# A hybrid decoder layer on 8 cores: the normalised tiles of the first stage transposed by DMA in SBUF

## The edit

The transposes on TensorE, their bank and both copies go away. In their place SyncE issues a DMA with `transpose=True` from `xn` to `hT`, both in SBUF, for each tile, in the same queue as the loads of x. TensorE waits for that DMA before it reads the tile of `hT`, and VectorE waits for it before it writes `xn` again.

```diff
@@ bank_plan
     for j in range(NSTEP):
-        if j < NT:
-            take(("T", j), [6 + j % 2])
         for hv in v_step(j):
@@ semaphores
+        d_hT = [sem(f"d_hT{i}") for i in range(3)]
-        pe_T = sem("pe_T")
-        act_hT = sem("act_hT")
-        dve_hT = sem("dve_hT")
@@ wait_hT
-            te.wait_ge(dve_hT if t % 2 else act_hT, t // 2 + 1)
+            te.wait_ge(d_hT[t % 3], 16 * (t // 3 + 1))
@@ tensor_engine
-            def transposes(t):
-                n = rows(t)
-                b = BANKS[("T", t)][0]
-                wait_empty(te, ("T", t))
-                te.wait_ge(dve_xn, t + 1)
-                for k in range(KC):
-                    i = te.transpose(bankT(b)[:, k, 0:n], xn(t)[0:n, k * 128:(k + 1) * 128], ident[0:n, 0:n])
-                i.then_inc(pe_T, 1)
             for j in range(NSTEP):
-                if j < NT:
-                    transposes(j)
                 for half, t in v_step(j):
                     v_half(half, t)
@@ scalar_engine
-                if j < NT and j % 2 == 0:
-                    copy_hT(j)
@@ vector_engine, norm_x
                 if t >= 3:
-                    ve.wait_ge(pe_T, t - 2)
+                    ve.wait_ge(d_hT[t % 3], 16 * (t // 3))
...
-                if j < NT and j % 2:
-                    copy_hT(j)
@@ sync_engine
+            def transpose_x(t):
+                n = rows(t)
+                sp.wait_ge(dve_xn, t + 1)
+                sp.dma_start(out=hT[:, :, t * 128:t * 128 + n], in_=xn(t)[0:n, :], transpose=True).then_inc(d_hT[t % 3], 16)
+
             load_x(0)
             sp.dma_start(out=npre, in_=norm_pre.broadcast_to([128, D])).then_inc(d_npre, 16)
             load_x(1)
             sp.wait_ge(d_r[1], 16)
             load_x(2)
             sp.dma_start(out=nsg, in_=sg_norm.broadcast_to([128, D])).then_inc(d_nsg, 16)
+            transpose_x(0)
             sp.wait_ge(d_r[3], 16)
-            for t in range(3, NT):
+            load_x(3)
+            for t in range(4, NT):
+                if t > 4:
+                    transpose_x(t - 4)
                 load_x(t)
+            for t in range(NT - 4, NT):
+                transpose_x(t)
```

More of the change, by code:

```diff
@@ L380, in wait_empty @@
                     te.wait_ge(dve_nv, V_NO[old[1:]] + 1)
-                elif old[0] == "T":
-                    wait_hT(te, old[1])
                 else:
@@ L643, in square_x @@
                     accum_out=smalls[0:n, sx(t):sx(t) + 1])._wait_ge(d_x[t % 4], 16 * (t // 4 + 1)).then_inc(act_ssx, 1)
[L645 to L648, removed]
             def square_v(half, t):
```

## The computation

```python
def rms_norm(x, g):
    xf = x.astype(jnp.float32)
    var = jnp.mean(xf * xf, axis=-1, keepdims=True)
    return (xf * lax.rsqrt(var + EPS) * g.astype(jnp.float32)).astype(x.dtype)

h = rms_norm(x, norm_pre)                      # x: tokens x 1024
proj = h @ w_in                                # 1024 x 5120
u, v, g_sg, x_lru, g_lru = jnp.split(proj, [...], axis=-1)
z = rms_norm(v.reshape(B, T, 4, 256), sg_norm.reshape(4, 256))
... # spatial gating of z, RG-LRU of x_lru, merge, output projection, embedding gate
```

## Where the time went without the edit

| | |
|---|---|
| time, median of 3 runs | 764.64 us (lowest 763.83) |
| time of the profiled execution | 762.51 us |
| its span, slowest core | 761.2 us (cores: 758.6 to 761.2) |
| TensorE busy | 710.3 us, 93% |
| VectorE, ScalarE, GpSimd busy | 57%, 49%, 14% |
| granted TensorE clock, mean of a core | 0.995 to 0.999 |
| chain that ended last | TensorE 74%, ScalarE 9%, VectorE 9%, DMA 3% |

### One profiled run, no edit

How to read it: one execution, slowest core, us unless ns; L and a number is a source line. 1 busy time by engine, 2 the same in 40 slices (tenths; PEclk the granted TensorE clock), 3 DMA queues, 4 the chain that set the end, 5 groups by cost and what they waited for, 6 DMA issues and landing times.

```text
span 761.2 us, 10569 instructions; the slowest of 8 cores (758.6 to 761.2 us)
## 1 busy us (share of the span) xinstructions
PE 710.3 (93%) x4006; PEld 339.3 (45%) x4006; DVE 437.3 (57%) x581; ACT 371.8 (49%) x554; POOL 106.4 (14%) x165
## 2 busy tenths in 40 slices
PE   0599999999999999999999999999999899999995
PEld 0244444444444444444444444444444344444442
DVE  3578674678696968769773331331331356655664
ACT  1577545958677785867763112112112044544442
POOL 3667430010101001010111001001001010000000
PEclk9999999999999999999999999999999999999999
DMA  8866143321303031230336313113113804443322
GB/s 188 209 177 149 18 75 50 56 31 27 56 0 56 1 56 17 40 56 1 56 58 147 63 28 55 30 29 54 30 28 75 174 28 136 117 135 112 111 96 70
DMA packets 21044, 55.11 MB, mean 72 GB/s; under 512 B 2626, under 2 KB 2946, under 8 KB 20612
## 3 DMA queue, kind: packets, MB, share of 16 engines
q0 software_dynamic: 12240, 25.20, 21.5%
q1 hardware_dynamic: 8096, 28.59, 12.3%
q10 hardware_dynamic: 660, 0.65, 0.3%
HBM read 69.92 MB, written 9.72 MB: 105 GB/s over the span
## 4 chain that ended last, share of the span: by engine, by line
PE 74%; ACT 9%; DVE 9%; issue 4%; DMA 3%; POOL 0%; DVEq 0%; ACTq 0%; POOLq 0%; SPq 0%
PE psA L427 44%; PE psA L564 8%; PE psA L592 8%; PE psA L414 6%; DVE mg L947 5%; ACT mg L683 2%; ACT S L696 2%; PE psA L435 2%; PE psA L458 2%; PE psA L611 2%; DMA ring<-wst 2%; ACT mg L682 1%; DVE mg L964 1%; ACT L696 1%; ACT S L701 1%
## 5 line engine op out<-in xcount | busy, mean ns | idle before, releaser
L427 PE MATMUL psA<-hT,ring 128*128 128x512 bf16 x1536 | 339.4, 379 | 9.3 <-DVE mg L964 9.0
L427 PEld LDWEIGHTS psA<-hT,ring 128*128 128x128 bf16 x1536 | 148.3, 98 | 185.1 <-issue 10.9
L1131 POOL DMA_DIRECT2D ring<-wst x80 | 43.0, 546 | 413.1 <-PE psA L468 231.4
L1026 DVE SCALAR_TENSOR_TENSOR S<-S,psA 128x1024 f32<-128x1024 f32 x16 | 19.5, 1221 | 110.3 <-PE psA L427 110.3
L1135 POOL TENSOR_TENSOR smalls<-smalls,nhalf 128x2 f32<-128x2 f32 (+2 forms) x68 | 56.7, 838 | 184.2 <-DVE smalls L1070 144.0
L947 DVE SCALAR_TENSOR_TENSOR mg<-mg,pv 128x1024 f32<-128x1024 f32 x48 | 61.7, 1285 | 27.4 <-ACT mg L683 26.0
L768 ACT ACTIVATE S<-psA,hb 128x1024 f32<-128x1024 f32 x16 | 17.8, 1115 | 117.5 <-PE psA L427 116.9
L564 PE MATMUL psA<-ring,mg 128*128 128x512 bf16 (+1 forms) x272 | 63.0, 387 | 3.5 <-issue 3.4
L592 PE MATMUL psA<-hT,zy 128*128 128x512 bf16 (+1 forms) x272 | 64.3, 379 | 0.0
L414 PE MATMUL psA<-ring,hT 128*128 128x512 bf16 (+1 forms) x272 | 63.3, 385 | 0.3 <-DVE hT L874 0.2
L427 PE MATMUL psA<-zy,ring 128*128 128x512 bf16 x256 | 56.6, 379 | 0.0
(11 more groups left out here) (128 smaller groups left out, 847.0 us busy)
## 6 DMA issues: line engine op xcount, KB each, us to landing
ring<-wst POOLq DMA_DIRECT2D x80, 256.0 KB, 6.1
ylru<-xin SPq DMA_DIRECT2D x16, 512.0 KB, 5.2
hT<-xin SPq DMA_DIRECT2D x16, 512.0 KB, 5.4
yout<-ylru SPq DMA_DIRECT2D x16, 512.0 KB, 4.0
hT<-wpg POOLq DMA_DIRECT2D x2, 1024.0 KB, 19.4
S<-pin POOLq DMA_DIRECT2D x1, 1056.0 KB, 10.8
ylru<-norm_pre SPq DMA_DIRECT2D x1, 512.0 KB, 7.3
ylru<-sg_norm SPq DMA_DIRECT2D x1, 512.0 KB, 9.5
```

Of the source, the lines that this page charges most:

```text
L427: m = mm(psA[:, BANKS[key][h], :], lhsT=ring[:, i % NRING, k, :], rhs=src[:, k, c0:c0 + 512], start=(k == 0), stop=(k == KC - 1))
L1026: stt(out=ta(v), in0=ta(v), scalar=1.0, in1=pair(("bA", v)), op0=ALU.add, op1=ALU.mult)._wait_ge(pe_bA, v + 1).then_inc(dve_t1, 1)
L1131: ge.dma_start(out=ring[:, i % NRING].rearrange("p k n -> p (k n)"), in_=wst[i]).then_inc(d_r[i % NRING], 16)
```

## Expected

DMA was taken to bound the first stage: 60 + 42 us at a share of 0.9 ends at about 114 us, plus some 11 us of TensorE work, near 125 in place of 100: 25 us slower, 790 us, between 756 and 880.

## On the chip

Run time went up by 1.8%.

The changed kernel takes 778.67 us (median of 4 runs, 777.51 to 779.83), the kernel before 764.64 us (median of 3, 763.83 to 766.82): a ratio of 1.0177, with a 95% interval of 1.0142 to 1.0213. It is slower by 13.5 us or so, and the interval reaches over 2%. Some executions of any of these kernels fall into a slower state, in which the cores of one die show a lower clock (one of the kernel before took 895.05 us): they are left out of all times and ratios here, and of a trace that fell into it only the other die is read.

What follows compares the result with a forecast made beforehand.

Steps and rivals of the forecast that it cites:

- The mechanism: First 100 us: 17 DMA transposes in the x queue add 42 us to 60 us of DMA work, lengthening the stage.
- the 25 that were forecast: First stage: ends near 125 us in place of 100, 25 us slower, giving 790 us.
- each transpose waits behind a load of x in its queue and delays the next one: Queue that loads x: 17 added DMA transposes of 256 KB each share it, each waiting behind a load and delaying the next.
- The gain: First stage, TensorE: of 10.9 us of removed transposes only those after 40 us are on the path; 5 us, at most 10.9.
- the case in which the kernel gets no slower: First stage: tiles take 0.9 us, 15 us in all, fit idle DMA time; TensorE keeps the 5 us; about 760 us.
- 2.5 us in the middle: DMA transpose of one tile: the middle of 0.9 and 4.1 us of all 16 engines, 42 us for 17 tiles.
- the upper bound: DMA transpose of one tile: rows moved in 1,024 pieces of 256 bytes at no less than 64 ns each, 4.1 us.
- 60 + 42 at a share of 0.9 ends at about 114 us, and six half tiles of TensorE work, some 11 us, follow: First stage's end: existing plus added DMA work, then TensorE work after the last transpose; ends near 125 us, not 100.
- The ceiling of 0.9: First stage: DMA share at which the 60 + 42 us of work was taken to run, ending at about 114 us.

## Looking back

### Why the prediction was right, and where its sum was not

The forecast was slower, 790 us in a range of 756 to 880; the kernel takes 778.7 us. The ratio of 1.0177 lies within 2%, which had been given a chance of 0.30, with an interval that reaches into the slower outcome, which had 0.68. The mechanism was right: the transposes' DMA time fills the first stage and TensorE waits for it. The loss of 13.5 us is half of the 25 that were forecast.

**The main cause of the outcome.** The first stage had its DMA engines busy for 60 us of its 100 us, most of it before 60 us. The 17 transposes add 34 us of DMA time there (26 to 34 by core), beside the loads of x and the weights, and TensorE, which used to be full from 60 us on, waits for their landing: 23.8 us between its products on the slowest core, where it had waited 4.2 us. Three runs show that this is DMA time. With transposes that nobody waits for added to the kernel before, it became 8.6 us slower all the same. With five weight transfers moved out of the second half of the stage, and nothing else, it ended at 105.7 us in the mean of the cores in place of 111.1. With all weights moved away from the transposes it ended at 103.3 us, with 8.3 us of waits between its products in place of 18.1, though it began 6.5 us later.

The forecast also said that each transpose waits behind a load of x in its queue and delays the next one; that isn't the main cause. With the weights moved the transposes still stood there, and still held SyncE for 1.2 us each, but landed in a median of 3.2 to 3.9 us by core in place of 4.4 to 7.0. With a queue of their own, and the loads of x in that of the weights, they landed later (median 6.4 us against 4.4 on the same core) and the kernel lost 20 us more.

**The gain.** Half of the 10.9 us of TensorE's transposes, 5 us, was said to be won; it entered only the case in which the kernel gets no slower. With the transposes left out altogether the kernel was 4.9 us faster. The size was right and the reason was not, so the agreement is luck: the forecast took the gain from transposes that stand between the products, but the stage began 6 us earlier and became hardly shorter (74.5 us against 74.8), since TensorE then met new waits, the longest on the slowest core 6.89 us for weights.

**The transpose itself.** Between 0.9 and 4.1 us of all engines were given for a tile, with 2.5 us in the middle; the trace after shows 2.0 us (1.5 to 2.0 by core). That the tile moves in pieces of 256 bytes, the assumption of the upper bound, was right: the change added 17,440 packets of under 512 bytes, about 1,026 for a tile. Their price was not: 64 ns each were assumed, and 33.6 us x 16 / 17,440 is 31 ns. A plain copy in such pieces took 1.1 us. The Trainium skill (VectorE: DVE Perf Modes, The three transpose paths) gives 1309 ns for one block of 128x128 by DMA against 390 ns on TensorE. The figures do not add up over blocks here: eight of them landed in as little as 2.6 us, and TensorE took 0.61 us for eight.

**The step of the sum that was off** was the end of the stage: "60 + 42 at a share of 0.9 ends at about 114 us, and six half tiles of TensorE work, some 11 us, follow". The ceiling of 0.9 was read from the kernel before; here the share went to 1.16 from 20 to 40 us, and 96 us of DMA work were done by 100 us. The DMA engines fell idle at 101 us, not at 114 (a share of 0.56 from 100.5 to 101.0 us and of 0.00 in the next half microsecond). The last tile that TensorE waited for, the 16th of 17, was used from 100.26 us on, and from there came nine half tiles in 16.0 us, not six in 11; so many follow in the kernel before too, in 16.04 us from 84.54 us on. The three that were left out, some 5 us, hid a part of the other error. Together the stage ended at 116.7 us on the slowest core, where 125 was forecast. That is 15.9 us later than before, not 25.

**What the sum left out.** The products took 69.7 us in place of 63.3, 6.4 us that no term held. Behind waits of 22.8, 5.9 and 3.3 us eight of them took 3.57, 3.57 and 3.21 us, and 1.89 us without a wait. The granted clock shows a part of this: it was 0.57 from 44.4 to 47.7 us and from 82.7 to 86.3 us, nearer to its lower level of 1.2 GHz than to 2.4, right behind waits of 3.3 and 7.9 us. Behind the first two waits the granted clock was 1.00; what slowed the products there is not shown. And the cores drew apart, from 2.7 us between the first and the last at the end of the stage to 13.6 us; the mean core lost 11 us, the slowest 16, and the slowest is the metric.

**What stays open.** Whether a transpose and a casting weight transfer in flight together slow each other beyond the time of both was not settled. The 8.6 us of transposes that nobody waits for and the 4.9 us of gain leave about 10 us of the changed kernel's 13.5 for the wait on the landing itself, but only if such parts add, which no run shows.

### What to carry to other kernels

Before work moves from a full engine to DMA, see whether DMA is idle in that very stretch: read the DMA share window by window, not over the span (here 0.9 in the first 40 us, and a mean of about a third). If a consumer is in order and has no slack, count the time from issue to landing (a median of 4.4 to 7.0 us by core here) against the 1.6 us of the eight transposes on TensorE (0.61 us) and ScalarE's copy (1.0 us). Before such a change, move the other transfers of the stretch out of the way: with all weights moved the stage ended at 103.3 us in place of 111.1. Then look at what the move costs: the products began 6.5 us later, and the kernel stayed 5.6 us slower than with its transposes on TensorE.

### What the runs showed of the hardware that had not been expected

- A DMA transpose of 128x1024 bfloat16 with nothing else in flight: from 60 to 62 us of the changed kernel 909 packets were busy 60.3% of 16 engines, 21 ns each. Their busy times overlap, so the rate is read from their number: 825 of them ran from 61 to 62 us, some 210 GB/s, and at that rate a tile of about 1,026 takes some 1.2 us.

```profile
q1 hardware_dynamic: 909, 0.23, 60.3%
```

  The Trainium skill (DMA: Bandwidth & Descriptors, Latency and other measured facts) has 261 GB/s for one kernel, with a non-contiguous middle dimension. The rate here is lower.
- The instruction that issues a transpose held SyncE for 1.26 us in the median and for up to 5.8 us, the one that issues a copy in the same pieces for 0.61 us in the median.
- The sum of the packets' busy time can exceed the window: a DMA share of 1.16. A share of 0.9 isn't yet a ceiling.
